# Five weight splits moved from VectorE to GpSimd, and the convolution taps dealt out anew

## The chip, the cores and the metric

The kernel runs on one core of a Trainium2 chip. The metric is the device time of one execution in microseconds (us). The engines are named as in the profile: PE is TensorE, DVE is VectorE, ACT is ScalarE, POOL is GpSimd, SP is the engine that issues the weight loads.

## The reference

A sequence of 256 tokens of width 1024 runs through a first block and then a two-layer second block. Only the head of the first block matters here:

```python
h = rmsnorm(x, norm1_g[l])
z = h @ w_in[l] + b_in[l]
glu_val, glu_gate, q, k, v, g_conv, g_attn = jnp.split(z, [c0, c1, c2, c3, c4, c5], axis=-1)

conv_out = conformer_conv(glu_val, glu_gate, conv_w[l], conv_b[l],
                          conv_ln_g[l], conv_ln_b[l], w_conv_out[l])

q = rope(q.reshape(B, S, N_Q_HEADS, HEAD_DIM), positions)
k = rope(k.reshape(B, S, N_KV_HEADS, HEAD_DIM), positions)
v = v.reshape(B, S, N_KV_HEADS, HEAD_DIM)
attn_out = swa_sink_attention(q, k, v, attn_sinks[l]) @ w_attn_o[l]

merged = jax.nn.sigmoid(g_conv) * conv_out + jax.nn.sigmoid(g_attn) * attn_out
```

`conformer_conv` forms u = val * sigmoid(gate) and runs a causal convolution of 31 taps over it, channel by channel, then a layer norm, a silu and a projection. The attention has 16 query heads and 2 key heads. Behind it come an expert layer that gathers rows of a table for each token, and the second block.

## The kernel before

Every engine has its own written-out instruction list, and semaphores order them. Weights arrive as chunks of up to 2 MB in a ring of three slots (`chunk_list`, L82). A chunk that is used at reduced precision is treated in two parts of 128x2048. For each part ScalarE rounds the raw weights to fp32r (`split_high`, L1387, instruction at L1402, counted by `hi_split`), and then the low half, raw minus high, is subtracted in place over the raw weights (`split_low`, L1821, instruction at L1824, counted by `lo_split`). TensorE waits for the low half (`wait_part`, L934) and forms three products per tile of a matrix product: high by high, high by low and low by high (`split_products`, L928).

The parts of layer -2 are the early ones. Numbers 0 to 5 belong to the GLU weights, 6 to 9 (`EARLY_Q`) to the query weights q1, and 10 (`EARLY_KV`) to kv1. Parts share four high buffers in turn (`part_slot`, L282).

TensorE's order in this stretch (from L1057): transposes of the normed input, the GLU products (the first chunk at full precision, the next six parts split), q1 in four tiles, kv1 in two, six gates, transposes of the rotated queries and keys (`wait_ge(rope_ready)`, L1083), one gate, then the attention loop (`attention`, L887) with eight more gates between the heads (`GATE_AFTER_HEAD`, L109). A head of the loop is: transpose the probabilities of head h, scores of head h + 2, values of head h - 1, and a gate after the odd heads up to 13. Products go to six PSUM banks in a fixed order (`fill_list`, L181); a bank is taken again when it was emptied.

VectorE's order (from L1984) is: for each of the eight GLU blocks, form u (L2012), subtract a low half, and run some convolution taps; subtract two further low halves with taps between; add the bias to q, k and v once they are copied out of PSUM (L2027); rotate them in two token tiles (L2036 to L2044, `rope_ready`); then taps; then the attention loop, where each of the 16 heads has two additions with a row maximum (L1801) followed by taps. What is left of the 248 taps is done in `conv_sum` (L2046), which then sums y over the channels (L2049, 3.7 us). Taps are scheduled by count alone: `conv_taps(count)` takes the next ones in a fixed order, alternating between the two oldest unfinished blocks. A tap is `y = u * w + y` on 128x256 values (L2000); both u and y lie in SBUF.

GpSimd's list (from L710) loads small tables at the start, scales one (L725), waits for head 2 of the attention to store two scratch tables to DRAM (L727 to L732), and from 268 us on issues the 256 gathers of the expert layer (L748). Each gather reads its row numbers from SBUF.

```python
TAPS_AFTER_GLU = (3, 7, 7, 7, 7, 7, 7, 4)
TAPS_BEFORE_KV, TAPS_AFTER_KV = 22, 24
TAPS_AFTER_ROPE = 34
TAPS_IN_HEAD = 8
```

Of the kernel before, what the change touches and what calls it, by code (L numbers as in the profile page):

```python
# [14 lines left out]
F32 = mybir.dt.float32  # L15
# [3 lines left out]
ALU = mybir.AluOpType  # L19
# [7 lines left out]
KD = D // P  # L27
# [81 lines left out]
GATE_AFTER_HEAD = {1: 8, 3: 9, 5: 10, 7: 11, 9: 12, 11: 13, 13: 14}  # L109
GATE_LAST = 15  # L110
CONV_TAPS = KD * TAPS
TAPS_AFTER_GLU = (3, 7, 7, 7, 7, 7, 7, 4)
TAPS_BEFORE_KV, TAPS_AFTER_KV = 22, 24
TAPS_AFTER_ROPE = 34
TAPS_IN_HEAD = 8
SCRATCH_HEAD = 2


# [111 lines left out]
EARLY = (("glu", 1), ("glu", 2), ("glu", 3), ("q1", 0), ("q1", 1), ("kv1", 0))  # L230
EARLY_GLU, EARLY_Q, EARLY_KV, EARLY_PARTS = 0, 6, 10, 11
NEARLY = 4
FEATURE_MAJOR = ("glu", "attno", "convout", "qa", "ka", "qd", "kd")
FIRST_PART = (6, 0)
FIRST_BLOCK = ("attno", "convout", "wout")
# [4 lines left out]
def part_chunk(layer, q):  # L240

    if layer == -2:
        return EARLY[q // 2], q % 2
    if layer < 0:
        return (FIRST_BLOCK[q // 4], q // 2 % 2), q % 2
    if layer == 0 and q < OUT:
        return ((("qa", "ka")[q % 2], 0), (q - 6) // 2)
    if layer == 1 and 4 <= q < 8:
        return ((("qd", "kd")[q % 2], 0), (q - 4) // 2)
    if q < OUT:  # L250
        return PROJECTIONS[layer][q // 2], q % 2
    if q < GU:
        return (OUTPUT[layer], (q - OUT) % 2), (q - OUT) // 2
    if q < DOWN:
        return ("gu%d" % layer, (q - GU) // 2), q % 2
    return ("down%d" % layer, (q - DOWN) // 2), q % 2


def part_end(layer, q):

    (name, i), side = part_chunk(layer, q)
    if name in FEATURE_MAJOR:
        return (name, i, side)
    if name == "kv1":
        return (name, i, 1)
    if layer < 0 or q < DOWN:
        return (name, i, 1) if side else None
    return (name, 1, 1) if q == LAYER_PARTS - 1 else None


PARTS = [(-2, q) for q in range(EARLY_PARTS)] + [(-1, q) for q in range(FIRST_PARTS)]
PARTS += [(layer, q) for layer in range(2) for q in range(FIRST_PART[layer], LAYER_PARTS)]
PART_NO = {p: n for n, p in enumerate(PARTS)}

PART_READ = {p: n + 1 for n, p in enumerate([p for p in PARTS if part_end(*p) is None])}

# [5 lines left out]
def part_slot(layer, q):  # L282

    if layer == -2:
        return q % NEARLY
    if layer < 0:
# [35 lines left out]
def build(nc, stream, early_query, consts, t5const, params, rows, keys_in, late_rows, x_in, positions, t5_in, rpb_in, uv, out):  # L322
    with ExitStack() as ctx:
# [3 lines left out]
        def sem(name):  # L327
            return ctx.enter_context(nc.semaphore(name))
# [160 lines left out]
        part_read = sem("part_read")  # L489
        hi_split = sem("hi_split")  # L490
        lo_split = sem("lo_split")
        h_split = sem("h_split")
        silu_done = sem("silu_done")
        gu_high = sem("gu_high")
# [92 lines left out]
        def part_of(buffer, layer, q):  # L587

            chunk, side = part_chunk(layer, q)
            w = buffer[:, CHUNK_NO[chunk] % NSLOT, :]  # L590
            if chunk[0] in FEATURE_MAJOR:
                return w.rearrange("p (k n) -> p k n", k=KD)[:, :, 256 * side:256 * side + 256]
            return w[:, 2048 * side:2048 * side + 2048].rearrange("p (k n) -> p k n", k=KD)

        def part_raw(layer, q):
            return part_of(ring, layer, q)

        def part_high(layer, q):

            if layer == -2:  # L600
                return e_hi[part_slot(layer, q)][:, :].rearrange("p (k n) -> p k n", k=KD)
            if layer < 0:
                return f_hi[part_slot(layer, q)][:, :].rearrange("p (k n) -> p k n", k=KD)
            if OUT <= q < GU:
                return o_hi[layer][q - OUT][:, :].rearrange("p (k n) -> p k n", k=KD)
            tensor = mw_hi if layer == 0 and q < OUT else w_hi
            return tensor[:, part_slot(layer, q), :].rearrange("p (k n) -> p k n", k=KD)

        def part_low(layer, q):

            return part_of(ring_lo, layer, q)
# [98 lines left out]
        def _(gp):  # L710
# [13 lines left out]
            gp.dma_start(keys.rearrange("p m n -> p (m n)"), keys_in).then_inc(keys_landed, 16)  # L724
            nc.gpsimd.tensor_scalar(rpb_pad, rpb_pad, TABLE_SCALE, None, ALU.mult).then_inc(rpb_scaled, 1)  # L725
            gp.wait_ge(rpb_scaled, 1)
            gp.wait_ge(bank_filled, FILL_NO["att1", "T", SCRATCH_HEAD] + 1)  # L727
            gp.dma_start(rpb_dram.rearrange("h r g c -> (h r) g c"),
                         rpb_pad.unsqueeze(1).to_broadcast([HEADS2 * RPB_ROWS, GRID, P])).then_inc(rpb_stored, 16)
# [46 lines left out]
        def _(pe):  # L776
# [155 lines left out]
                return nc.tensor.matmul(dst, lhsT[1], rhs[0], start=False, stop=stop)  # L932

            def wait_part(layer, q):  # L934
                pe.wait_ge(lo_split, PART_NO[layer, q] + 1)
                return [part_high(layer, q), part_low(layer, q)]

            def split_feature_major(layer, q, halves):
# [263 lines left out]
            for t in range(NT):  # L1202
                if t:
                    pe.wait_ge(sums_added, 2 * t)
                for k in range(SLOTS):
                    n = SLOTS * t + k
# [523 lines left out]
        def _(dve):  # L1730
# [8 lines left out]
            def after(n):  # L1739
                dve.wait_ge(vector_step, n)  # L1740
# [80 lines left out]
            def split_low(layer, q):  # L1821

                dve.wait_ge(hi_split, PART_NO[layer, q] + 1)
                V.tensor_tensor(part_low(layer, q), part_raw(layer, q), part_high(layer, q).bitcast(F32), ALU.subtract  # L1824
                                ).then_inc(lo_split, 1)
# [135 lines left out]
            for t in range(NT):  # L1961
                n = mark(V.tensor_scalar(angles[:, 0, t, :], c_("inv"), posf[:, t:t + 1], None, ALU.mult))
# [24 lines left out]
            def conv_taps(count):  # L1987

                for _ in range(count):
                    open_blocks = [m for m in range(block_ready[0]) if taps_done[m] < TAPS][:2]  # L1990
                    if not open_blocks:
                        return
                    turn_taken[0] += 1
                    m = open_blocks[turn_taken[0] % len(open_blocks)]
                    w = taps_done[m]
                    taps_done[m] += 1
                    src, tap = u[:, m, w:w + S], conv_w[:, m, w:w + 1]
                    if w:
                        after(tap_step[m])
                        ins = V.scalar_tensor_tensor(y[:, m, :], src, tap, y[:, m, :], ALU.mult, ALU.add)  # L2000
                    else:
                        ins = V.tensor_scalar(y[:, m, :], src, tap, par_("conv_b")[:, m:m + 1], ALU.mult, ALU.add)
                    if w == TAPS - 1:
                        ins.then_inc(conv_ready, 1)
                    else:
                        tap_step[m] = mark(ins)

            for m in range(KD):
                dve.wait_ge(sigmoid_ready, m + 1)
                name = ("glu", m // 2, m % 2)  # L2010
                b = wait_filled(dve, name)
                V.scalar_tensor_tensor(u[:, m, TAPS - 1:], b[:, 0:S], par_("b_glu")[:, m:m + 1], glu_sig[:, m, :],  # L2012
                                       ALU.add, ALU.mult).then_inc(emptied_sem(name), 1)
                wait_emptied(dve, name)
                block_ready[0] = m + 1
                split_low(-2, m + 1)
                conv_taps(TAPS_AFTER_GLU[m])
            split_low(-2, KD + 1)
            conv_taps(TAPS_BEFORE_KV)
            split_low(-2, EARLY_KV)  # L2020
            conv_taps(TAPS_AFTER_KV)
            dve.wait_ge(row_landed, 16)
            V.tensor_scalar(nsink, row_("sinks"), -1.0, None, ALU.mult)
            for t in range(NT):
# [25 lines left out]

            attention(att1, TAPS_IN_HEAD, conv_sum)

# [40 lines left out]
            for i in range(2):  # L2093
                for pair in range(2):
# [3 lines left out]
                    m = 4 * i + 2 * pair  # L2098
# [385 lines left out]
```

## Time and profile before

| | |
|---|---|
| median of 3 runs | 1610.43 us (1609.79 to 1614.58) |
| profiled execution | 1606.35 us, span on the core 1604.6 us |
| mean granted clock of TensorE | 0.98 |
| busy, share of span | PE 90%, DVE 63%, ACT 40%, POOL 20% |
| chain that ended last | PE 63%, DMA 20%, DVE 10%, ACT 4% |

The shares are averages over stages that differ. The stretch from 30 to 185 us is the first block's projections and attention; from 268 to about 945 us the gathers of the expert layer run; the rest is the second block. Times in rows count from the start of the span. In a timeline row the bracket at the end tells how long the engine was idle before the work and what released it. Matmul times are pipelined, so that a busy TensorE isn't always at its peak.

### The profile page before, as it was taken

The numbers are of one execution on the slowest core, as the hardware profiler recorded it, in microseconds if no ns is written. First come the engines' busy times: TensorE is split into PE (matmuls) and PEld (weight loads), VectorE is DVE, ScalarE is ACT, GpSimd is POOL, SyncE is SP. The second block draws the span as 40 slices with busy tenths as digits, with TensorE's granted clock in tenths as the row PEclk, the third lists the DMA queues.
The fourth block names the chain that finished last, engine by engine and source line by source line (L and its number), as shares of the span: only waits on it lengthen the run. The fifth ranks groups of instructions, "written<-read, shape, count | busy, mean of one in ns | idle before, by whom it ended". The sixth has DMA issues, their size and how long they took to land.

```text
span 1604.6 us, 16913 instructions
## 1 busy us (share of the span) xinstructions
PE 1444.3 (90%) x6102; PEld 1002.9 (63%) x6102; DVE 1016.8 (63%) x1989; ACT 646.6 (40%) x1313; POOL 314.9 (20%) x298
## 2 busy tenths in 40 slices
PE   7998898989977777787887779989999999999998
PEld 6987897745533322332333237777888879878886
DVE  6999976857767767777665543336555455565553
ACT  4423672333333334433333224454444335544442
POOL 2000001244444444444434410400000000000000
PEclk9999899999999999999999999999999999999999
DMA  7546455999999999999999955413544444255451
GB/s 295 201 168 136 120 211 206 399 406 420 413 421 420 421 419 417 414 396 421 412 411 417 420 221 194 164 54 111 204 183 184 162 179 152 89 193 201 166 201 62
DMA packets 52213, 428.59 MB, mean 267 GB/s; under 512 B 6697, under 2 KB 6841, under 8 KB 10145
## 3 DMA queue, kind: packets, MB, share of 16 engines
q0 software_dynamic: 40464, 279.18, 43.6%
q1 hardware_dynamic: 11664, 148.33, 24.3%
q8 instruction: 49, 0.80, 0.2%
q14 instruction: 36, 0.29, 0.0%
HBM read 422.49 MB, written 4.98 MB: 266 GB/s over the span
## 4 chain that ended last, share of the span: by engine, by line
PE 63%; DMA 20%; DVE 10%; ACT 4%; issue 2%; POOL 0%; SPq 0%; DVEq 0%; ACTq 0%; POOLq 0%
DMA pool<-uv,experts 19%; PE psum L930 12%; PE psum L931 12%; PE psum L932 12%; PE psum L797 11%; PE psum L1218 11%; PE psum L831 3%; DVE pool L2232 3%; DVE pool L2000 2%; PE psum L877 1%; DVE ring_lo L1824 1%; ACT diag L1660 1%; ACT xn L1310 1%; DVE att L1801 1%; ACT coef L1654 1%
## 5 line engine op out<-in xcount | busy, mean ns | idle before, releaser
L1218 PE MATMUL psum<-pool,diag 128*128 128x512 f32 x1024 | 479.1, 617 | 113.3 <-ACT diag L1660 113.2
L2232 DVE CUSTOM_DVE_ANT_0 pool<-pool,xn 128x1024 f32<-128x1024 f32 x256 | 313.4, 1226 | 195.7 <-DMA pool<-uv,experts 193.3
L1218 PEld LDWEIGHTS psum<-pool,diag 128*128 128x128 f32 x1024 | 193.2, 196 | 390.2 <-issue 210.9
L748 POOL DMA_INDIRECT pool<-uv,experts x256 | 283.9, 1109 | 512.5 <-PE psum L1218 362.7
L1824 DVE TENSOR_TENSOR ring_lo<-ring,w_hi 128x2048 fp32r<-128x2048 f32 x76 | 173.9, 2292 | 114.5 <-ACT w_hi L1402 114.5
L1650 ACT ACTIVATE acts<-dots 128x2 f32<-128x2 f32 x128 | 26.0, 203 | 369.7 <-DVE dots L2232 369.5
L1402 ACT ACTIVATE w_hi<-ring 128x2048 fp32r<-128x2048 f32 x76 | 144.4, 1908 | 65.5 <-PE psum L932 37.0
L930 PE MATMUL psum<-w_hi,h_hi 128*128 128x512 f32 x400 | 161.3, 403 | 2.5 <-DVE ring_lo L1824 0.9
L931 PE MATMUL psum<-ring_lo,h_hi 128*128 128x512 f32 x400 | 157.1, 393 | 0.0
L932 PE MATMUL psum<-w_hi,h_lo 128*128 128x512 f32 x400 | 156.1, 390 | 0.0
L797 PE MATMUL psum<-hT,ring 128*128 128x256 f32 (+1 forms) x544 | 115.5, 372 | 0.8 <-issue 0.8
L797 PEld LDWEIGHTS psum<-hT,ring 128*128 128x128 f32 x544 | 99.0, 198 | 16.2 <-issue 3.1
L2000 DVE SCALAR_TENSOR_TENSOR pool<-pool,par 128x256 f32<-128x256 f32 x240 | 98.0, 478 | 0.2
L1660 ACT ACTIVATE diag<-cst,coef 128x128 f32<-128x128 f32 x256 | 89.4, 394 | 7.7 <-PE psum L1218 3.5
L930 PEld LDWEIGHTS psum<-w_hi,h_hi 128*128 128x128 f32 x400 | 75.1, 188 | 21.4 <-issue 3.1
L932 PEld LDWEIGHTS psum<-w_hi,h_lo 128*128 128x128 f32 x400 | 75.2, 188 | 18.7
L931 PEld LDWEIGHTS psum<-ring_lo,h_hi 128*128 128x128 f32 x400 | 74.9, 187 | 15.3
L930 PE MATMUL psum<-w_hi,gu_hi 128*128 128x512 f32 x176 | 70.1, 398 | 0.0
L931 PE MATMUL psum<-ring_lo,gu_hi 128*128 128x512 f32 x176 | 69.1, 392 | 0.0
L932 PE MATMUL psum<-w_hi,gu_lo 128*128 128x512 f32 x176 | 68.7, 390 | 0.0
L1654 ACT ACTIVATE coef<-acts,gates 128x1 f32<-128x1 f32 x256 | 61.4, 287 | 4.2
L1306 ACT ACTIVATE pool<-psum 128x512 f32<-128x512 f32 (+1 forms) x47 | 23.0, 505 | 86.9 <-PE psum L797 60.4
(327 smaller groups left out, 2161.0 us busy)
## 6 DMA issues: line engine op xcount, KB each, us to landing
ring<-stream SPq DMA_DIRECT2D x65, 2048.0 KB, 7.7
pool<-uv,experts POOLq DMA_INDIRECT x256, 12.5
ring<-stream SPq DMA_DIRECT2D x3, 1024.0 KB, 4.9
t_scratch<-tab POOLq DMA_DIRECT2D x1, 2048.0 KB, 56.3
rpb_scratch<-tab POOLq DMA_DIRECT2D x1, 1792.0 KB, 22.7
ring<-stream SPq DMA_DIRECT2D x1, 1792.0 KB, 8.3
row<-rows POOLq DMA_DIRECT2D x1, 1672.0 KB, 11.4
ring<-stream SPq DMA_DIRECT2D x1, 1664.0 KB, 6.6
```

The costliest lines, as they stand in the source:

```text
L748: gp.indirect_dma_start(out=gath[:, n % NROWS, :], out_offset=None, in_=uv, in_offset=bass.IndirectOffsetOnAxis(ap=experts[:, n:n + 1], ax ...
L797: last = nc.tensor.matmul(dst, lhsT, rhs, start=(i == 0), stop=(i == len(pairs) - 1))
L930: nc.tensor.matmul(dst, lhsT[0], rhs[0], start=start, stop=False)
L931: nc.tensor.matmul(dst, lhsT[0], rhs[1], start=False, stop=False)
L932: return nc.tensor.matmul(dst, lhsT[1], rhs[0], start=False, stop=stop)
L1218: last = nc.tensor.matmul(psum[:, RB + half, :], diag[:, n % NDIAG, :], gath[:, n % NROWS, D + 512 * half:D + 512 * half + 512], start=k = ...
L1402: nc.scalar.activation(part_high(layer, q), part_raw(layer, q), ACT.Copy).then_inc(hi_split, 1)
L1654: ins = nc.scalar.activation(coef[:, b, j:j + 1], acts[:, b, j:j + 1], ACT.Copy, scale=gates[:, n:n + 1])
L1660: nc.scalar.activation(diag[:, n % NDIAG, :], ident, ACT.Copy, scale=coef[:, b, j:j + 1]).then_inc(diag_ready, 1)
L1824: V.tensor_tensor(part_low(layer, q), part_raw(layer, q), part_high(layer, q).bitcast(F32), ALU.subtract).then_inc(lo_split, 1)
L2000: ins = V.scalar_tensor_tensor(y[:, m, :], src, tap, y[:, m, :], ALU.mult, ALU.add)
L2232: ins = V.tensor_tensor_reduce(out=row_u, in0=row_u, in1=xn[:, n // SLOTS, :], scale=1.0, scalar=0.0, op0=ALU.mult, op1=ALU.add, accum_out ...
```

## The change

The five low halves of the query and kv parts (6 to 10 of layer -2) are no longer subtracted by VectorE. GpSimd does it, each once ScalarE has rounded that part, and counts them on a semaphore of its own, `pool_lo_split`, on which TensorE waits for these parts. The five stand in GpSimd's list behind the scaling of the small table and ahead of the wait for attention head 2. VectorE's low halves are numbered anew without them.

The taps are dealt out anew. After the last three GLU blocks there are 12, 12 and 9 instead of 7, 7 and 4. In place of 22 and 24 taps around the kv1 subtraction there are 56 ahead of the rotation. In each attention head there are 6 instead of 8. The 34 behind the rotation stay.

```diff
--- before.py
+++ after.py
@@ -109,10 +109,10 @@
 GATE_AFTER_HEAD = {1: 8, 3: 9, 5: 10, 7: 11, 9: 12, 11: 13, 13: 14}
 GATE_LAST = 15
 CONV_TAPS = KD * TAPS
-TAPS_AFTER_GLU = (3, 7, 7, 7, 7, 7, 7, 4)
-TAPS_BEFORE_KV, TAPS_AFTER_KV = 22, 24
+TAPS_AFTER_GLU = (3, 7, 7, 7, 7, 12, 12, 9)
+TAPS_BEFORE_ROPE = 56
 TAPS_AFTER_ROPE = 34
-TAPS_IN_HEAD = 8
+TAPS_IN_HEAD = 6
 SCRATCH_HEAD = 2
 
 
@@ -230,6 +230,7 @@
 EARLY = (("glu", 1), ("glu", 2), ("glu", 3), ("q1", 0), ("q1", 1), ("kv1", 0))
 EARLY_GLU, EARLY_Q, EARLY_KV, EARLY_PARTS = 0, 6, 10, 11
 NEARLY = 4
+POOL_LOWS = [(-2, q) for q in range(EARLY_Q, EARLY_PARTS)]
 FEATURE_MAJOR = ("glu", "attno", "convout", "qa", "ka", "qd", "kd")
 FIRST_PART = (6, 0)
 FIRST_BLOCK = ("attno", "convout", "wout")
@@ -271,6 +272,7 @@
 PARTS = [(-2, q) for q in range(EARLY_PARTS)] + [(-1, q) for q in range(FIRST_PARTS)]
 PARTS += [(layer, q) for layer in range(2) for q in range(FIRST_PART[layer], LAYER_PARTS)]
 PART_NO = {p: n for n, p in enumerate(PARTS)}
+VECTOR_LOW_NO = {p: n for n, p in enumerate(p for p in PARTS if p not in POOL_LOWS)}
 
 PART_READ = {p: n + 1 for n, p in enumerate([p for p in PARTS if part_end(*p) is None])}
 
@@ -489,6 +491,7 @@
         part_read = sem("part_read")
         hi_split = sem("hi_split")
         lo_split = sem("lo_split")
+        pool_lo_split = sem("pool_lo_split")
         h_split = sem("h_split")
         silu_done = sem("silu_done")
         gu_high = sem("gu_high")
@@ -724,6 +727,10 @@
             gp.dma_start(keys.rearrange("p m n -> p (m n)"), keys_in).then_inc(keys_landed, 16)
             nc.gpsimd.tensor_scalar(rpb_pad, rpb_pad, TABLE_SCALE, None, ALU.mult).then_inc(rpb_scaled, 1)
             gp.wait_ge(rpb_scaled, 1)
+            for p in POOL_LOWS:
+                gp.wait_ge(hi_split, PART_NO[p] + 1)
+                nc.gpsimd.tensor_tensor(part_low(*p), part_raw(*p), part_high(*p).bitcast(F32), ALU.subtract
+                                        ).then_inc(pool_lo_split, 1)
             gp.wait_ge(bank_filled, FILL_NO["att1", "T", SCRATCH_HEAD] + 1)
             gp.dma_start(rpb_dram.rearrange("h r g c -> (h r) g c"),
                          rpb_pad.unsqueeze(1).to_broadcast([HEADS2 * RPB_ROWS, GRID, P])).then_inc(rpb_stored, 16)
@@ -932,7 +939,10 @@
                 return nc.tensor.matmul(dst, lhsT[1], rhs[0], start=False, stop=stop)
 
             def wait_part(layer, q):
-                pe.wait_ge(lo_split, PART_NO[layer, q] + 1)
+                if (layer, q) in POOL_LOWS:
+                    pe.wait_ge(pool_lo_split, POOL_LOWS.index((layer, q)) + 1)
+                else:
+                    pe.wait_ge(lo_split, VECTOR_LOW_NO[layer, q] + 1)
                 return [part_high(layer, q), part_low(layer, q)]
 
             def split_feature_major(layer, q, halves):
@@ -2013,12 +2023,10 @@
                                        ALU.add, ALU.mult).then_inc(emptied_sem(name), 1)
                 wait_emptied(dve, name)
                 block_ready[0] = m + 1
-                split_low(-2, m + 1)
+                if m + 1 < EARLY_Q:
+                    split_low(-2, m + 1)
                 conv_taps(TAPS_AFTER_GLU[m])
-            split_low(-2, KD + 1)
-            conv_taps(TAPS_BEFORE_KV)
-            split_low(-2, EARLY_KV)
-            conv_taps(TAPS_AFTER_KV)
+            conv_taps(TAPS_BEFORE_ROPE)
             dve.wait_ge(row_landed, 16)
             V.tensor_scalar(nsink, row_("sinks"), -1.0, None, ALU.mult)
             for t in range(NT):
```

## Rows read from the trace of the kernel before

**Rows 1.** Chain of waits, 0 to 300 us: start us, us, what.

```profile
112.09 2.18 PE psum L831 x20
114.28 3.46 PE psum L797 x16
117.73 0.67 PE psum L877 x4
118.42 0.35 DVE att L1801
...
119.19 3.17 DVE pool L2000 x8
```

**Rows 2.** Windows, from:to: length, PE, PEld, DVE, ACT, POOL busy, PEclk, DMA share, GB/s.

```profile
131.80:139.50 7.70, 6.93 (x42) 6.23 (x42) 7.70 (x25) 3.12 (x12) 1.51 (x2) 1.00 0.80 156
...
150.36:153.77 3.41, 3.41 (x11) 2.87 (x11) 3.41 (x12) 0.97 (x5) 0.00 (x0) 0.50 0.51 53
```

**Rows 3.** Waits of TensorE, 91 to 180 us: us in total, times, longest.

```profile
PE psum L831 <- ACT att L1356: 4.9, 6, 1.4
PE psum L797 <- ACT att L1306: 1.5, 1, 1.5
PE psum L797 <- DVE att L1787: 0.5, 1, 0.5
```

**Rows 4.** Timeline, VectorE: start us, us, engine line op out<-in xcount.

```profile
54.54 2.29 DVE L1824 TENSOR_TENSOR ring_lo<-ring,e_hi 128x2048 fp32r<-128x2048 f32 x1 [0.20 <-ACT e_hi L1402]
56.75 2.85 DVE L2000 SCALAR_TENSOR_TENSOR pool<-pool,par 128x256 f32<-128x256 f32 x7
...
92.27 2.81 DVE L2027 TENSOR_TENSOR pool<-pool,row 128x2560 f32<-128x2560 f32 x1
...
99.38 0.36 DVE L2043 COPY pool<-pool 128x128 f32<-128x128 f32 x2
...
104.19 9.98 DVE L2000 SCALAR_TENSOR_TENSOR pool<-pool,par 128x256 f32<-128x256 f32 x25
...
122.95 3.25 DVE L2000 SCALAR_TENSOR_TENSOR pool<-pool,par 128x256 f32<-128x256 f32 x8
```

**Rows 5.** Timeline, ScalarE, 40 to 140 us, same columns.

```profile
52.53 1.91 ACT L1402 ACTIVATE e_hi<-ring 128x2048 fp32r<-128x2048 f32 x1
...
58.25 1.91 ACT L1402 ACTIVATE e_hi<-ring 128x2048 fp32r<-128x2048 f32 x1
63.53 0.47 ACT L1519 ACTIVATE pool<-psum,par 128x256 f32<-128x256 f32 x1 [3.37 <-PE psum L932]
63.90 3.71 ACT L1402 ACTIVATE e_hi<-ring 128x2048 fp32r<-128x2048 f32 x2
69.10 0.60 ACT L1306 ACTIVATE pool<-psum 128x512 f32<-128x512 f32 x1 [1.49 <-PE psum L932]
...
75.14 1.91 ACT L1402 ACTIVATE e_hi<-ring 128x2048 fp32r<-128x2048 f32 x1
...
91.41 0.39 ACT L1306 ACTIVATE pool<-psum 128x256 f32<-128x256 f32 x1 [2.45 <-PE psum L932]
```

**Rows 6.** Timeline, GpSimd, 1000 to 1604 us, same columns.

```profile
1033.13 6.68 POOL L771 TENSOR_TENSOR tab<-tab,cst 128x3072 f32<-128x3072 f32 x1 [1.06 <-DMA tab<-rpb_scratch]
```

**Rows 7.** Timelines of VectorE and GpSimd at 342 and 651 us, same columns.

```profile
341.97 1.23 DVE L2232 CUSTOM_DVE_ANT_0 pool<-pool,xn 128x1024 f32<-128x1024 f32 x1 [1.37 <-DMA pool<-uv,experts]
...
342.08 1.93 POOL L748 DMA_INDIRECT pool<-uv,experts  x1 [6.79 <-PE psum L1218]
344.32 0.94 POOL L748 DMA_INDIRECT pool<-uv,experts  x1 [0.30 <-issue]
...
650.81 1.22 DVE L2232 CUSTOM_DVE_ANT_0 pool<-pool,xn 128x1024 f32<-128x1024 f32 x1
...
651.95 1.22 DVE L2232 CUSTOM_DVE_ANT_0 pool<-pool,xn 128x1024 f32<-128x1024 f32 x1
...
651.32 1.53 POOL L748 DMA_INDIRECT pool<-uv,experts  x1 [0.30 <-issue]
```

## The prediction

> **What bounds the kernel now.** I read the chain of waits first, for the stretch that the change touches (54 to 185 us). The chain follows back what released each piece of work. Before the attention loop it is on TensorE: the transposes of the rotated queries at 112.09, a gate of 3.46 us, and the first scores at 117.73. From there it is on VectorE's convolution taps inside the loop, one group of eight per head, the first at 119.19 [rows 1], the next at 122.95 [rows 4]. A pair of heads takes 7.70 us, 3.85 a head, and the busy times of that window show the slack under the bound: VectorE is busy for all of 7.70 us, TensorE for 6.93 [rows 2]. TensorE's own waits between 91 and 180 us come to 4.9 + 1.5 + 0.5 = 6.9 us [rows 3]. So from 118 us on VectorE time is worth wall time, up to about 7 us; before 112 us it is covered. The cover is readable: the rotation of the first token tile is ready at 99.38 + 0.36 = 99.7 us [rows 4], and TensorE asks for it at 112.1 [rows 1], a slack of 12.4 us.
>
> **What is taken from VectorE.** Five subtractions of 128x2048, each 2.29 us long with the next instruction 2.21 us behind its start [rows 4], make 5 x 2.21 = 11.05 us. A tap costs (9.98 - 0.08) / 25 = 0.396 us [rows 4]. Up to the rotation the new lists hold 3 + 7 + 7 + 7 + 7 + 12 + 12 + 9 + 56 = 120 taps against 49 + 46 = 95, so 25 more, or 9.9 us. If nothing else happened, the rotation would start 1.15 us sooner than at 92.27, but its last input is copied at 91.41 + 0.39 = 91.8 us [rows 5]; nothing is won there. The attention loop then holds 248 - 154 = 94 taps instead of 119, and the pace of a head on VectorE falls from 3.85 to 3.85 - 2 x 0.396 = 3.06 us. A pair would need 6.1 us, less than TensorE's 6.93, so TensorE takes over as the bound. The gain in the loop is therefore not 9.9 us but TensorE's 6.9 us of waits, plus at most the 1.7 us lost while the clock stood at 0.50 (1.2 instead of 2.4 GHz) for 3.41 us from 150.36, just after TensorE's wait of 1.5 us [rows 2, 3]: 7 to 8.6 us, say 7.5.
>
> **What GpSimd gets.** Its only two-input operation in this trace took 6.68 us for 3072 elements a partition [rows 6]; by length, 2048 take 6.68 x 2/3 = 4.45 us, five of them 22.3 us. The high halves end at 52.53 + 1.91 = 54.4, 60.2, 65.8, 67.6 and 77.05 us [rows 5]. The lows would be ready at about 59, 64.8, 70.4, 74.9 and 81.7. TensorE needs them in turn. Its last GLU fill ends at 63.5 (ScalarE's sigmoid follows at 63.53) and one query tile takes 69.10 - 63.53 = 5.6 us, the time to the first copy of one [rows 5]. So it needs the first low from 63.5, the second half a tile later (66.3), the third after two tiles (74.6), the fourth at 77.4 and the fifth after four tiles (85.8). The tightest margin is 66.3 - 64.8 = 1.5 us. So by duration alone no product waits. On GpSimd's queue the five stand ahead of the two scratch stores; those wait for a head of the attention anyway, so nothing is delayed by them. The new signal replaces an old one in each wait of TensorE; that costs nothing by itself. VectorE's own count of lows skips these five and later waits count alike.
>
> **The unknown cost: do the two engines run side by side?** The low halves read two SBUF tensors, and every tap but the first of a block also reads two (u and y). In this trace VectorE ran nothing during GpSimd's one two-input operation, so that price isn't shown directly. The nearest rows are GpSimd's gathers, which read their row numbers from SBUF. One that starts at 342.08 during a VectorE operation with two SBUF inputs (341.97 to 343.20) takes 1.93 us, ending 0.81 us after it; the gather behind it takes 0.94 [rows 7]. At 651.32 the same: it ends at 652.85, 0.82 us after the operation that ended at 652.03, though the next such operation had begun back to back at 651.95 [rows 7]. In all, 52 of the 256 gathers take over 1.3 us, and each of them ends 0.81 to 0.82 us behind the end of a VectorE operation with two SBUF inputs. I read two things in it. The two engines don't share that read: one waits for the whole instruction of the other. And GpSimd gets its turn between two VectorE instructions, even with VectorE back to back. For a gather the read is tiny and VectorE loses nothing; a subtraction reads for all its 4.45 us.
>
> The bounds for VectorE's loss are then 0 (its operations pass GpSimd's) and 5 x 4.45 = 22.3 us (it stands still during each); a loss that goes beyond is excluded, as GpSimd does nothing else then. A gain is excluded too. I take 22.3, by the gathers, which are the nearest rows. The Trainium skill (SBUF — State Buffer, section "Who interferes with whom") states this for both directions: a VectorE instruction with two SBUF inputs contends with a GpSimd instruction that reads SBUF, and whoever is first keeps the shared interface for its whole instruction. By the gathers the trace agrees for GpSimd's half; VectorE's half no row here shows. Without that half the sum would be the -7.5 us of the first rival.
>
> **The sum.** VectorE reaches the rotation at 92.27 - 11.05 + 9.9 + 22.3 = 113.4 us instead of 92.27. The first tile is ready 7.5 us later at 120.9, the second at about 125.4, where TensorE asked at 112.1: the slack of 12.4 us is gone and TensorE stands for about 9 us. VectorE's 34 taps after the rotation (34 x 0.396 = 13.5 us) put its first head at 138.9 instead of 118.42 us [rows 1]: +20.5 us. The loop then gives back 7.5. TensorE has by then done the gate that before kept it from the first turn until 117.73 + 0.67 + 3.46 = 121.9 [rows 1]; the exponentials still stand between, so of the 3.46 us I count 1.5 as given back. +20.5 - 7.5 - 1.5 = +11.5 us. TensorE's new stands, about 9 us before 121 and several more before 141, are longer than the wait before the clock fell at 150.36 [rows 2]; a 3.41 us stretch at half clock inside the loop costs 1.7 us, one of them may be new: 0 to +3, I take +0.5. Forecast +12 us. All behind the loop (mean, output products, gathers) hangs on its end and shifts with it. The profiled execution took 1606.35 us (span 1604.6), 4.1 below the median of the runs, 1610.43; I add the 12 to each: about 1618.4 for a run like the profiled one, 1622.4 for the median.
>
> **The rivals.**
> First, no interference on VectorE: only GpSimd waits, at most one tap (0.4 us) per subtraction, inside the 1.5 us margin. For it: no VectorE operation in the trace is seen to be held up. Against it: one that reads the same way as the gathers are held up by should be held in turn. It gives -7.5: 1603.
> Second, the engines alternate within an instruction. GpSimd reads two elements where VectorE reads one of the second tensor, so VectorE might lose about half of the time, 11 us: it reaches its first head 11 - 1.2 = 10 us late, the loop and the first turn give 9 back: about +1, 1611; with a loss of 17 us +6. Against it is that the gathers wait to the full end of the operation.
> Third, a late part: GpSimd is put off by back-to-back taps and TensorE waits for the low half of the second query part, 1.5 us of margin. It decides once GpSimd loses over 1.5 us in two turns; its price before 91 us vanishes under VectorE's lag if that exists, and is at most 2 to 4 us alone. It is a small addition rather than a case. That the change doesn't do what it says (five subtractions on GpSimd) I see no way for; the order of taps is the same list cut elsewhere.
>
> **How the numbers follow.** Full block 0.68, sharing 0.16, no interference 0.14, anything else 0.02. The full block spans +6 (GpSimd holds the read for 3.6 us of its 4.45 only, so 4.3 us less, and the loop gives all of 8.6) to +18 (two more half-clock stretches and a late part): 1616 to 1629. With sharing, down to 1609; what is left out below is the case without interference. Range 1609 to 1630. A measurement of this kernel can tell 0.3%, 4.8 us, from no change. Faster: no interference, 0.14. Same: most of sharing, 0.16. Slower: 0.70.
>
> **What would show it.** In the changed profile the taps between 54 and 82 us should stand in gaps of 4.4 us, or show durations of over 4 us, at each GpSimd subtraction; the rotation should start near 113 us, TensorE wait about 9 us from 112 for the transposes, the first head of VectorE stand near 139, and the pace of a pair of heads be near 6.9 us. If the taps keep their 0.396 us pace beside GpSimd and the rotation starts at 91.8, the first rival holds and the loop ends some 8 us sooner. If GpSimd's subtractions take far more than 4.5 us, the engines share.

## The result and the profile after

| | before | after |
|---|---|---|
| median | 1609.79 us (7 runs, 1604.36 to 1614.58) | 1621.43 us (7 runs, 1617.61 to 1627.04) |
| profiled execution | 1606.35 us | 1617.61 us |

The ratio is 1.0066, 95% interval 1.005 to 1.0083: the change makes the kernel 11.6 us slower. The page of the changed kernel gives the span and the shares of the chain that ended last:

```profile
span 1615.7 us, 16913 instructions
...
PE 57%; DMA 21%; DVE 15%; ACT 5%; issue 2%; POOL 1%; SPq 0%; DVEq 0%; ACTq 0%; POOLq 0%
```

VectorE's part of the chain has gone from 10 to 15%, TensorE's from 63 to 57%. Next the timeline of VectorE (start us, us, engine line op out<-in xcount); the taps are at L2010 now, the bias ahead of the rotation at L2035:

```profile
52.23 22.32 DVE L2010 SCALAR_TENSOR_TENSOR pool<-pool,par 128x256 f32<-128x256 f32 x12
...
74.99 9.12 DVE L2010 SCALAR_TENSOR_TENSOR pool<-pool,par 128x256 f32<-128x256 f32 x12
...
110.20 2.82 DVE L2035 TENSOR_TENSOR pool<-pool,row 128x2560 f32<-128x2560 f32 x1
...
117.32 0.36 DVE L2051 COPY pool<-pool 128x128 f32<-128x128 f32 x2
...
52.63 4.83 DVE L2010 SCALAR_TENSOR_TENSOR pool<-pool,par 128x256 f32<-128x256 f32 x1
...
68.51 4.86 DVE L2010 SCALAR_TENSOR_TENSOR pool<-pool,par 128x256 f32<-128x256 f32 x1
```

Twelve taps take 22.32 us, where 12 x 0.396 = 4.75 is their price, and the next twelve 9.12. Within them single taps of the same size are recorded with 4.83 and 4.86 us. There are five such taps in all, 24.1 us together instead of 5 x 0.48. GpSimd's timeline shows what they stood for:

```profile
52.32 4.86 POOL L732 TENSOR_TENSOR ring_lo<-ring,e_hi 128x2048 fp32r<-128x2048 f32 x1 [22.41 <-ACT e_hi L1412]
57.97 4.78 POOL L732 TENSOR_TENSOR ring_lo<-ring,e_hi 128x2048 fp32r<-128x2048 f32 x1 [0.78 <-ACT e_hi L1412]
63.62 9.47 POOL L732 TENSOR_TENSOR ring_lo<-ring,e_hi 128x2048 fp32r<-128x2048 f32 x2 [0.87 <-ACT e_hi L1412]
74.85 4.61 POOL L732 TENSOR_TENSOR ring_lo<-ring,e_hi 128x2048 fp32r<-128x2048 f32 x1 [1.77 <-ACT e_hi L1412]
```

GpSimd's subtraction starts at 52.32, VectorE's tap at 52.63 ends at 57.46, 0.28 us behind the end of the subtraction at 57.18. The pair at 63.62 is two instructions, and one tap (68.51) stands for the second. Four of the five subtractions start as ScalarE's rounding of that part ends, the fourth as the third ends. Two rows of the rounding:

```profile
50.26 1.91 ACT L1412 ACTIVATE e_hi<-ring 128x2048 fp32r<-128x2048 f32 x1
...
55.98 1.91 ACT L1412 ACTIVATE e_hi<-ring 128x2048 fp32r<-128x2048 f32 x1
```

The rounding of the first of the five parts starts at 50.26, in the kernel before at 52.53 [rows 5]: ahead of the change this execution happened to be 2.3 us quicker. I therefore count lags from that row, in every kernel. The rotation starts 110.20 - 50.26 = 59.9 us behind it instead of 92.27 - 52.53 = 39.7 [rows 4, 5], 20.2 us later. TensorE's waits between 91 and 190 us (in total, times, longest) answer to [rows 3]:

```profile
PE psum L838 <- DVE pool L2051: 10.5, 2, 7.9
PE psum L838 <- ACT att L1366: 4.3, 3, 2.8
PE psum L804 <- DVE att L1797: 0.5, 1, 0.5
```

The 10.5 us for the rotation are new. 2.8 us of the 4.3 are the wait for the first head, so that inside the loop little is left of the 6.9 us. The chain of waits answers to [rows 1]. First heads are at 135.80, last ones at 186.33, the subtraction of the mean at 194.08:

```profile
135.80 0.40 DVE att L1811
...
150.19 4.12 PE psum L804 x22
...
156.90 4.12 PE psum L804 x22
...
163.62 4.12 PE psum L804 x22
...
186.33 0.40 DVE att L1811
...
194.08 2.29 DVE pool L2070
```

and the matching rows of the kernel before:

```profile
118.78 0.40 DVE att L1801
...
178.40 0.40 DVE att L1801
...
184.96 2.30 DVE pool L2062
```

The loop takes 186.33 - 135.80 = 50.5 us instead of 178.40 - 118.78 = 59.6, so it gives back 9.1 us. Up to 169 us the chain runs over TensorE, and a pair of heads takes 156.90 - 150.19 = 6.71 us. At the mean the lag is (194.08 - 50.26) - (184.96 - 52.53) = 11.4 us. The two spans differ by 1615.7 - 1604.6 = 11.1: the lag of 11.4, less the head start of 2.3, and 2.0 us that come behind the mean. That last part, from the mean to the end, takes 1418.7 to 1426.5 us in the profiled executions of all the kernels here, in no order that follows from their edits. So the lag of 11.4 is what the change does up to the mean, and its nearness to the 11.6 of the medians is in part luck. Busy times by window show the clock (columns as in [rows 2]):

```profile
113.65:127.30 13.65, 7.00 (x26) 6.15 (x27) 13.51 (x30) 3.57 (x6) 0.00 (x0) 0.50 0.00 0
...
150.20:156.90 6.70, 6.70 (x44) 6.14 (x44) 6.11 (x21) 2.97 (x12) 0.88 (x1) 1.00 0.87 168
```

From 113.65 on, while TensorE waits for the rotation, the granted clock is 0.50 for 13.65 us, and at 150.2 it is 1.00, with TensorE busy all of a pair's 6.7 us.

### The profile page after: what moved, and what is told of

Same layout as the page of the kernel before. It is cut to its first block, busy times and chain, and to the rows that moved or that the text cites. A ratio compares the mean times of both kernels' runs of the same rounds, so it can differ in the third digit from the quotient of the medians.

```text
span 1615.7 us, 16913 instructions
## 1 busy us (share of the span) xinstructions
PE 1443.6 (89%) x6102; PEld 1003.1 (62%) x6102; DVE 1027.8 (64%) x1984; ACT 646.4 (40%) x1313; POOL 337.4 (21%) x303
## 3 DMA queue, kind: packets, MB, share of 16 engines
q1 hardware_dynamic: 11664, 148.33, 24.1%
## 4 chain that ended last, share of the span: by engine, by line
PE 57%; DMA 21%; DVE 15%; ACT 5%; issue 2%; POOL 1%; SPq 0%; DVEq 0%; ACTq 0%; POOLq 0%
DMA pool<-uv,experts 19%; PE psum L937 11%; PE psum L938 11%; PE psum L939 11%; PE psum L804 10%; PE psum L1228 10%; DVE pool L2010 6%; DVE pool L2240 3%; PE psum L838 2%; PE psum L884 2%; DVE ring_lo L1834 1%; DMA ring<-stream 1%; ACT diag L1670 1%; ACT xn L1320 1%; POOL pool L755 1%
## 5 line engine op out<-in xcount | busy, mean ns | idle before, releaser
L2010 DVE SCALAR_TENSOR_TENSOR pool<-pool,par 128x256 f32<-128x256 f32 x240 | 119.7, 570 | 0.3
L939 PEld LDWEIGHTS psum<-w_hi,h_lo 128*128 128x128 f32 x400 | 75.2, 188 | 18.5
## 6 DMA issues: line engine op xcount, KB each, us to landing
row<-rows POOLq DMA_DIRECT2D x1, 1672.0 KB, 11.1
```

## The experiments

Each experiment stands beside its own runs of the kernel before, so that figure differs a little from one to the next.

**Nobody subtracts.** This puts a number on what is at stake: VectorE relieved, GpSimd idle.

```diff
-            for p in POOL_LOWS:
-                gp.wait_ge(hi_split, PART_NO[p] + 1)
-                nc.gpsimd.tensor_tensor(part_low(*p), part_raw(*p), part_high(*p).bitcast(F32), ALU.subtract
-                                        ).then_inc(pool_lo_split, 1)
...
-                    pe.wait_ge(pool_lo_split, POOL_LOWS.index((layer, q)) + 1)
+                    pe.wait_ge(hi_split, PART_NO[layer, q] + 1)
+                    return [part_high(layer, q), part_high(layer, q)]
```

> Nobody computes the five low halves (the products take the high half in their place, so that part of the computation is left out); TensorE waits for the high halves; all else as in the change. It is the world in which GpSimd's work costs VectorE nothing. Theory and the first rival alike: rotation at 91.8, first head at 118.4, the loop at TensorE's pace, 6.9 us a pair: -7.5 us against before, -19 against the changed kernel, of which GpSimd's share is all. If it comes out near the changed kernel, GpSimd's subtractions are not what costs.

Measured: 1602.09 us against 1611.72 before, ratio 0.9939 (0.9925 to 0.9952), -9.6 us. GpSimd's five instructions alone are thus worth 9.6 + 11.6, some 21 us, against the changed kernel. The gain is larger than the 7.5 expected. TensorE's waits from 91 to 172 us:

```profile
PE psum L834 <- ACT att L1363: 0.8, 2, 0.4
PE psum L800 <- DVE att L1794: 0.5, 1, 0.5
```

1.3 us instead of 6.9, which is the expected part. The rest is the pace: 6.71 us a pair as above, while I had taken the 6.93 us of busy time in [rows 2] for TensorE's floor. Nor is there a stretch at half clock in the loop, where the kernel before has 3.41 us at 0.50 [rows 2] (a window of it, columns as there):

```profile
118.00:172.00 54.00, 52.78 (x324) 47.30 (x323) 52.38 (x165) 25.04 (x92) 2.86 (x2) 1.00 0.62 138
```

From first to last head the loop takes 49.1 us against 59.6, so it gives back 10.5.

**The new deal of taps alone.**

```diff
-TAPS_AFTER_GLU = (3, 7, 7, 7, 7, 7, 7, 4)
-TAPS_BEFORE_KV, TAPS_AFTER_KV = 22, 24
+TAPS_AFTER_GLU = (3, 7, 7, 7, 7, 12, 12, 9)
+TAPS_BEFORE_KV, TAPS_AFTER_KV = 22, 34
...
-TAPS_IN_HEAD = 8
+TAPS_IN_HEAD = 6
```

> The taps dealt as in the change (56 + 9 + 12 + 12 ahead of the rotation, 6 in a head), all low halves on VectorE as before. Theory: VectorE reaches the rotation 9.9 us later (102.2), the first tile is ready at 109.6, inside TensorE's slack of 12.4 us, the second a little late; the first head comes 9.9 us later, the loop then goes at TensorE's pace and gives back 7 to 8.6 us and the first turn 1.5: 0 to +1.5 us against before. Rival (the new deal itself is what costs): +10 us.

Measured: 1611.43 against 1611.72, ratio 1.0004 (0.999 to 1.0017). By itself the deal costs nothing that the times can tell: VectorE's first head comes 8.6 us later, and the loop, 51.1 us long, gives back 8.5.

**The lows on GpSimd alone**, with the taps as before.

```diff
-TAPS_AFTER_GLU = (3, 7, 7, 7, 7, 12, 12, 9)
-TAPS_BEFORE_ROPE = 56
+TAPS_AFTER_GLU = (3, 7, 7, 7, 7, 7, 7, 4)
+TAPS_BEFORE_ROPE = 46
...
-TAPS_IN_HEAD = 6
+TAPS_IN_HEAD = 8
```

> The five low halves on GpSimd as in the change, but the taps dealt as before (46 ahead of the rotation, 8 in each head). Theory (VectorE stands still during each GpSimd subtraction): VectorE loses 22.3 us to the stands and is rid of 11.05, so everything on it comes 11 us later: rotation near 103, first head near 129.5, loop at 3.85 us a head as before. TensorE's wait for the rotation nearly vanishes (the first tile at 110.8 is inside the 112.1), yet the time is the same as the changed kernel's: +11 us against before. Rival (it is the new deal of taps, which puts 10 us of taps ahead of the rotation, that costs): without it the time is that of before or better, 0 to -1 us. Rival (engines side by side at no cost): -7 us or so.

Measured: 1618.15 against 1611.72, ratio 1.004 (1.0027 to 1.0054), +6.4 us. The rival that blamed the deal of taps falls, since the loss is there without it, and so does the one without interference. But 11 us was too much. Five taps stand as in the changed kernel, 21.4 us net, so 10.3 behind the 11.05 saved. VectorE's wait of 0.84 us ahead of its first head is used up, so its first head comes 9.0 us later, and at the mean the lag is 8.3. The rest of the way down to 6.4 lies behind the mean, where executions differ by more than that.

**The same two kernels again, and one between.** Because the first two results left 5 us between them, I ran the changed kernel, the one with the lows alone, and one more side by side. The third keeps 6 taps a head and moves 25 taps behind the rotation:

```diff
-TAPS_BEFORE_ROPE = 56
-TAPS_AFTER_ROPE = 34
+TAPS_BEFORE_ROPE = 31
+TAPS_AFTER_ROPE = 59
```

> The change with 25 of the taps moved from ahead of the rotation to behind it (31 and 59 instead of 56 and 34); the loop keeps 6 a head. Theory (what counts is how much VectorE has to do before its first head, not when the rotation is ready): the rotation starts near 100.3, TensorE's 10.5 us of waiting for it is gone, it waits as long for the first head instead, which stays at about +19 us, and the time is that of the changed kernel, +10 to +12 us against before. Rival (TensorE's wait for the rotation is a cost of its own, with the clock that falls behind it): 3 to 8 us below the changed kernel.

> The changed kernel as it is, to stand beside the other two on one chip: 1.0066 of before, within 1.005 to 1.0083.

> The first experiment's kernel again (lows on GpSimd, taps dealt as before), beside the changed one: it had come out at 1.0040 where 1.0066 was measured for the change. If the new deal costs something of its own once VectorE is late, it is again 3 to 5 us below the changed kernel; if the gap was chance, they are within 2 us.

Measured, against 1609.96 before: taps behind the rotation 1621.05 us, 1.0072 (1.0052 to 1.0092); the changed kernel 1621.94, 1.0067 (1.0048 to 1.0086); the lows alone 1618.62, 1.0048 (1.0029 to 1.0066). TensorE's waits from 91 to 190 us with the taps behind the rotation:

```profile
PE psum L838 <- ACT att L1366: 16.0, 2, 15.2
PE psum L838 <- DVE pool L2051: 1.7, 1, 1.7
```

The wait for the rotation is down from 10.5 to 1.7 us and the time is the same: TensorE waits for the first head instead, 15.2 us in one piece, and VectorE comes to that head as late as in the changed kernel, 85.2 us behind the first rounding. So the wait for the rotation, the most visible new wait of the changed profile, is not what costs; what counts is how late VectorE comes to its first head. Between the changed kernel and the lows alone there are 3.3 us this time and 5.2 (of before's level) the first; the intervals overlap in both. The traces, one of each run, say more. Lags against the kernel before, in us, counted from the first rounding:

| | rotation | first head | length of the loop | mean |
|---|---|---|---|---|
| before | 0 | 0 | 59.6 | 0 |
| changed | 20.2 | 19.3 | 50.5 | 11.4 |
| changed, again | 20.2 | 19.3 | 51.4 | 12.3 |
| taps behind the rotation | 10.3 | 19.3 | 51.0 | 11.9 |
| lows alone | 9.9 | 9.0 | 59.6 | 8.3 |
| lows alone, again | 9.3 | 8.4 | 59.3 | 7.3 |
| deal alone | 9.5 | 8.6 | 51.1 | 1.3 |
| nobody subtracts | -0.5 | -0.1 | 49.1 | -9.4 |

At the mean the changed kernel is 3.1 and 4.9 us behind the lows alone. So once VectorE is late the deal does cost, as far as two pairs of traces can show it: it puts the first head 10.3 and 10.9 us back, the loop returns 9.1 and 7.9, and the four taps that the new deal leaves for behind the last head put the sum over y 1.9 us back. Of the changed kernel's 11 to 12 us, 7 to 8 are thus the subtractions on GpSimd, and the rest comes from the deal together with them.

**Cut in four.** Is the port kept for an instruction, or are elements shared?

```diff
-                nc.gpsimd.tensor_tensor(part_low(*p), part_raw(*p), part_high(*p).bitcast(F32), ALU.subtract
-                                        ).then_inc(pool_lo_split, 1)
+                for c in range(4):
+                    k = slice(2 * c, 2 * c + 2)
+                    ins = nc.gpsimd.tensor_tensor(part_low(*p)[:, k, :], part_raw(*p)[:, k, :],
+                                                  part_high(*p).bitcast(F32)[:, k, :], ALU.subtract)
+                ins.then_inc(pool_lo_split, 1)
```

> Each GpSimd subtraction cut in four of 128x512, one behind the other. Theory (the port is held for an instruction, and the other engine gets its turn between two): instead of five taps of 4.84 us there are up to twenty of 1.2 to 1.7 us, a normal tap or none between them, and the sum of the stands is the same 22 us plus GpSimd's fixed cost of 20 instructions; GpSimd finishes each part later, by up to 4 x 0.4 us, and TensorE may wait for the second part. Time: that of the changed kernel within 3 us, so +11 to +14 against before. Rival (they share element by element): taps all stretched by the same factor, no matter how the work is cut.

One piece and its tap, VectorE's timeline first, then GpSimd's:

```profile
56.20 1.50 DVE L2013 SCALAR_TENSOR_TENSOR pool<-pool,par 128x256 f32<-128x256 f32 x1
...
55.96 1.46 POOL L734 TENSOR_TENSOR ring_lo<-ring,e_hi 128x512 fp32r<-128x512 f32 x1
```

Twenty taps stand, nineteen of them for about 1.51 us (one that came late for 1.00), exactly one for each piece: the engines take turns by instruction. The sum of the stands is 19 x 1.03 + 0.5 = 20.1 us, close to the 21.8 of the whole instructions. A quarter takes 1.44 us from start to start, and four of them 5.8 where one whole takes 4.6, because 0.40 us of each turn are the tap that runs in between. Time 1620.02 against 1611.72, 1.005 (1.0035 to 1.0065), +8.3: less than the +11 to +14 expected, and not to be told from the changed kernel's.

**What must GpSimd do to be in the way?** First it only writes:

```diff
-                nc.gpsimd.tensor_tensor(part_low(*p), part_raw(*p), part_high(*p).bitcast(F32), ALU.subtract
-                                        ).then_inc(pool_lo_split, 1)
+                nc.gpsimd.memset(part_low(*p).bitcast(F32), 0.0).then_inc(pool_lo_split, 1)
```

> In place of each subtraction GpSimd only writes zeros over the low half (same size, no SBUF input), so the low halves are left out of these products. Theory (what collides is the read of the second input): VectorE's taps keep their 0.396 us pace beside it, the rotation starts near 91.8 and the time is that without the subtractions, -7.5 us against before. Rival (any access of GpSimd to SBUF shuts VectorE out): the taps stand for the length of each memset, 5 x 1.5 to 2.5 us = 7 to 12 us, and the time is within 5 us of before.

The taps from 50 to 85 us (L2009 there: count, min/median/max ns), and one of GpSimd's writes:

```profile
L2009 DVE SCALAR_TENSOR_TENSOR pool<-pool,par x79: 465/473/486, 50.7 to 85.0; 128x256 f32<-128x256 f32 x79
...
54.06 1.82 POOL L732 MEMSET ring_lo<- 128x2048 f32 x1 [22.38 <-ACT e_hi L1411]
```

No tap with two SBUF inputs is longer than 486 ns beside writes of 1.82 us. Time 1600.16 against 1610.42, 0.9939 (0.9923 to 0.9956), the same ratio as with nothing on GpSimd. But the writes do hold up one instruction. The first tap of a block is another form, `tensor_scalar` with one SBUF input (L2011 there), which alone takes 0.40 us. The one of them that met a write, from 65.37 to 67.18, took 1.58 us and ended 0.14 us behind it:

```profile
65.74 1.58 DVE L2011 TENSOR_SCALAR pool<-pool,par 128x256 f32<-128x256 f32 x1
```

What sets this form apart comes out further below.

Then it reads one tensor:

```diff
-                nc.gpsimd.tensor_tensor(part_low(*p), part_raw(*p), part_high(*p).bitcast(F32), ALU.subtract
+                nc.gpsimd.tensor_scalar(part_low(*p), part_high(*p).bitcast(F32), 0.001, None, ALU.mult
                                         ).then_inc(pool_lo_split, 1)
```

> In place of each subtraction GpSimd scales the high half by 0.001 into the low half: one SBUF input instead of two, so these low halves are not the true ones. Theory (a read is enough): at each such instruction one tap stands until it ends, whatever its length (1.8 to 2.5 us if one input costs half of two), 5 x 2 = 10 us in sum. Rival (two inputs on both sides are needed for a collision): no tap is longer than 0.5 us.

VectorE's tap and GpSimd's instruction:

```profile
54.78 3.86 DVE L2010 SCALAR_TENSOR_TENSOR pool<-pool,par 128x256 f32<-128x256 f32 x1
...
54.60 5.50 POOL L732 TENSOR_SCALAR ring_lo<-e_hi 128x2048 fp32r<-128x2048 f32 x1 [22.75 <-ACT e_hi L1412]
```

Five taps stand again, so one input is enough. But the length was not what I expected: the one-input form takes 5.4 to 5.65 us, more than the subtraction, and VectorE is let in at about 58.64 - 0.48 = 58.2, 1.9 us ahead of the recorded end of 60.10. The stands sum to 15.9 us. One run, 1620.13 against 1610.42.

**What must VectorE do to be shut out?** First its taps get one SBUF input:

```diff
-                        ins = V.scalar_tensor_tensor(y[:, m, :], src, tap, y[:, m, :], ALU.mult, ALU.add)
+                        ins = V.tensor_scalar(y[:, m, :], src, tap, par_("conv_b")[:, m:m + 1], ALU.mult, ALU.add)
```

> The change as it is, but every tap is y = u * w + b (one SBUF input, y is not accumulated, so the convolution is left out): the same count of instructions on the same sizes. Theory: VectorE needs GpSimd's port only for a second SBUF input, so no tap is longer than 0.5 us beside a subtraction, and GpSimd's subtractions take 4.45 us without the 0.2 to 0.4 us of waiting. Rival (any VectorE access to SBUF is shut out): five taps of 4.8 us as in the changed kernel.

```profile
54.68 4.71 DVE L2010 TENSOR_SCALAR pool<-pool,par 128x256 f32<-128x256 f32 x1
```

My expectation failed: five taps stand for 4.7 us, though they read a single tensor. (Time of the one run: 1610.64 against 1610.42. It isn't to be compared with the changed kernel's, as these taps also run quicker, one in 0.32 us instead of 0.396.) What sets this form apart shows in the kernel before, in the groups of VectorE's instructions from 900 to 1300 us (count, then busy us and mean ns):

```profile
L1831 DVE SCALAR_TENSOR_TENSOR x<-x,small,row 128x1024 f32<-128x1024 f32 x1 | 1.3, 1284 | 0.0
...
L1838 DVE TENSOR_SCALAR xn<-x,small 128x1024 f32<-128x1024 f32 x1 | 0.8, 752 | 0.0
```

Both work on 128x1024. The form with one SBUF tensor takes about 750 ns, that with two 1284: the difference of 0.53 us is about half of 1024 elements at the 1.0 ns an element that lies between a subtraction of 2048 (2.29 us) and a tap of 256 (0.48). So I read it as taking two elements at a time, through both ports. The Trainium skill says so (VectorE: DVE Perf Modes, section "Mode 2×_2P"): in that mode each of the two read ports fetches one half of the same tensor, and it works for SBUF only. The trace agrees with its halved time. So "one input" was the wrong test. It takes a tap with one SBUF input that doesn't run at the doubled rate:

```diff
+            from_psum = [True]
+            still = psum[:, RB + 1, 0:S]
+            link(V.memset(still, 0.5))
...
-                        ins = V.scalar_tensor_tensor(y[:, m, :], src, tap, y[:, m, :], ALU.mult, ALU.add)
+                        ins = V.scalar_tensor_tensor(y[:, m, :], still if from_psum[0] else src, tap, y[:, m, :], ALU.mult, ALU.add)
```

> The change, but every tap ahead of the attention loop is y = p * w + y with p a fixed block of PSUM instead of u, so the convolution is left out; y is the only SBUF input and the instruction is the same kind as the one that forms u. The run with y = u * w + b had shown stands of 4.7 us for taps with one SBUF input, at the pace of 0.32 us. Theory (VectorE uses the shared read port for a second SBUF input, or for a single one that it reads two elements at a time, and for nothing else): no tap longer than 0.5 us beside GpSimd's subtractions, which take 4.6 us; rotation near 91.5, time about 10 us below before. Rival (any read of SBUF by VectorE is shut out): five taps of 4.7 to 4.9 us, rotation near 110.

The taps (count, min/median/max ns) and one of GpSimd's subtractions:

```profile
L2013 DVE SCALAR_TENSOR_TENSOR pool<-psum,par,pool x70: 469/472/484, 49.9 to 84.8; 128x256 f32<-128x256 f32 x70
...
52.45 4.63 POOL L732 TENSOR_TENSOR ring_lo<-ring,e_hi 128x2048 fp32r<-128x2048 f32 x1 [22.40 <-ACT e_hi L1412]
```

None of these taps is longer than 484 ns beside true subtractions of 4.63 us. The edit leaves the first tap of each block as it was, and the two of those that met a subtraction do stand, in the same trace:

```profile
63.95 4.57 DVE L2015 TENSOR_SCALAR pool<-pool,par 128x256 f32<-128x256 f32 x1
...
71.19 1.97 DVE L2015 TENSOR_SCALAR pool<-pool,par 128x256 f32<-128x256 f32 x1
```

So one trace shows both: the doubled form shut out, the form with an input from PSUM let through. Time of the one run: 1597.61 against 1609.96. The work on GpSimd is that of the change, and these taps are the same kind of instruction and the same size on VectorE, only without the second SBUF input. At the mean this kernel is 143.8 - 125.3 = 18.5 us ahead of the changed one, both counted from the first rounding.

**A version that beats both.** VectorE must be relieved without GpSimd. Three of the five parts (kv1 and the second query chunk) go at full precision from the raw weights, as the gates do, and need no halves at all:

```diff
-TAPS_AFTER_GLU = (3, 7, 7, 7, 7, 7, 7, 4)
-TAPS_BEFORE_KV, TAPS_AFTER_KV = 22, 24
-TAPS_AFTER_ROPE = 34
-TAPS_IN_HEAD = 8
+TAPS_AFTER_GLU = (3, 7, 7, 7, 7, 7, 7, 9)
+TAPS_BEFORE_ROPE = 66
+TAPS_AFTER_ROPE = 37
+TAPS_IN_HEAD = 6
...
-EARLY_GLU, EARLY_Q, EARLY_KV, EARLY_PARTS = 0, 6, 10, 11
+EARLY_GLU, EARLY_Q, EARLY_PARTS = 0, 6, 8
...
+            w = wait_chunk(pe, ("q1", 1))[:, 0:4096].rearrange("p (k n) -> p k n", k=KD)
+            token_major("q1", 1, w, hT, KD, 512)
+            token_major_chunks("kv1", 1, hT, 256)
```

> A way to relieve VectorE without GpSimd: the kv1 weights and the second query chunk (three of the five parts) are multiplied at full precision from the raw weights, as the gates are, so these parts need no high and no low half; low halves of the other two stay on VectorE, taps dealt to match (9 after the last GLU block, 66 ahead of the rotation, 37 behind it, 6 in a head). VectorE is rid of 3 x 2.21 = 6.6 us. TensorE pays for it: a full-precision product of 256 columns takes 3.46 / 8 = 0.43 us against 3 x 0.118 = 0.355, so two kv tiles cost +1.2 and two query tiles +2.6, in all +3.9 us. The loop gives back 7 to 8.6 us of waits: -3 to -4.7 us against before. Rival (TensorE's slack in the loop is already used up by latencies): 0 to +4 us.

Its chain of waits from 60 to 200 us, and a window of the loop:

```profile
117.86 3.46 PE psum L797 x16
...
128.63 4.12 PE psum L797 x22
...
135.34 4.12 PE psum L797 x22
...
178.57 2.26 DVE pool L2053
...
122.00:172.00 50.00, 49.18 (x301) 44.28 (x301) 48.39 (x159) 23.08 (x83) 2.86 (x2) 1.00 0.62 134
```

Measured: 1600.22 against 1610.42, ratio 0.9938 (0.9924 to 0.9951), -10.2 us, more than twice the gain expected. The price was right: the gate ahead of the loop starts at 117.86 instead of 114.28 [rows 1], +3.6 us. The return was set too small: most pairs of the loop take TensorE's 6.71 us, and the granted clock is 1.00 through it, where the kernel before had a stretch at 0.50 [rows 2]. At the mean it is 178.57 against 184.96, 6.4 us less, and the two profiled executions differ by 1604.6 - 1597.3 = 7.3 us in all. The other 2.9 of the 10.2 us between the medians these two traces don't show, and what they are stays open.

## Why the prediction was right, and where it was off

**The unknown cost** was the step that decided, and it held. Five stands of 4.45 us were to cost 22.3; measured are 24.1 - 5 x 0.478 = 21.8 us. What I had read in the gathers' waits, that one engine waits for the other's whole instruction and that GpSimd gets its turn between two of VectorE's, is borne out by the pieces: one tap stands for each instruction, whatever its length. The Trainium skill's rule (SBUF — State Buffer, section "Who interferes with whom") speaks of both directions, and the changed trace now agrees in the one that no row of before had shown, with 4.83 us for a tap of 0.48. The same section says that an instruction of GpSimd that only writes doesn't disturb VectorE's second input; the run with writes agrees, with 0.486 us at most for a tap with two SBUF inputs.

**GpSimd's durations**: 4.61 to 4.63 us undisturbed, not 4.45. Between this and the 6.68 us for 3072 elements [rows 6] lie 2.0 ns an element, which would leave a fixed part of some 0.5 us that scaling by length had missed; the two instructions differ in more than length, so that is an estimate. A stand came to 21.8 / 5 = 4.36 us, a little less than the instruction it stood for. The two errors cancel in part, so that the 22.3 came so close is some luck. No product waited for a low half, as said.

**The rotation and TensorE's wait**: +20.2 us for +21.1, and 10.5 us of waiting for about 9. As a step this held, but the experiment with the taps behind the rotation shows that it carries no cost of its own. In the sum it stood only as a station, and the first head is what counts: (135.80 - 50.26) - (118.78 - 52.53) = +19.3 us, forecast +20.5.

**The loop's return** was mis-sized. Where nothing stands on VectorE it is 10.5 us, for 7.5 forecast: I had taken TensorE's busy time of 6.93 us a pair as its floor, and it is 6.71. In the changed kernel 9.1 us come back, against 7.5 + 1.5 - 0.5 = 8.5 for the loop, the gate done in advance and the clock together.

**Small terms**: the 1.5 us for the gate and the 0.5 for the clock can't be seen apart. Two half-clock stretches came, 13.65 us from 113.65 and 6.83 us from 137.54, and TensorE was busy in 7.0 and 5.8 us of them. The first lies ahead of the first head, where VectorE is what holds up the work; the second lies inside the loop. The loops with 6 taps a head take 49.1 us where they have no half clock (nothing subtracted) and 50.5 to 51.4 where they have some (the changed kernel twice, and with the taps behind the rotation), so the clock was worth perhaps 1 to 2 us rather than 0.5; no run separates it from the rest. I left out that the last head now has four taps ahead of the sum over y, and the lag grows again by 1.2 us between the last head and the mean. These errors went both ways: forecast +12, at the mean +11.4, measured +11.6. The mechanism was right, and the last few tenths are luck.

**The new deal** had no term of its own. That it costs 3 to 5 us more once VectorE is late is contained in the steps above (all of its 9.9 us ahead of the loop counted, only part of it given back), but the prediction didn't set it apart from the subtractions.

**The rivals**: no interference falls by the stands. The gain that it promised is about what nothing on GpSimd gives (7.5 us forecast, 9.6 measured). Sharing by elements falls by the pieces. A late part didn't occur; the second low ended at 57.97 + 4.78 = 62.75.

## What to carry to other kernels

Work moved from a full VectorE to GpSimd is not relief if both read SBUF through the shared port: a subtraction that cost VectorE 2.2 us cost it 4.4 when GpSimd did it. Before such a move, list what VectorE runs at that time. Beside GpSimd's subtractions, operations with two SBUF inputs and the doubled ones with one are shut out; those with one input from PSUM and one from SBUF are not. GpSimd instructions that only write leave those with two SBUF inputs alone, but the doubled one that met such a write stood for 1.58 us. The longest new wait in a profile (10.5 us for the rotation) need not be the cost: move the work that it waits for, and see whether the time follows.

## What the runs showed of the hardware that I had not expected

A one-input operation of VectorE can be shut out as well as one with two (4.71 us for a tap of 0.41), when it runs at the doubled rate, and even by a GpSimd instruction that only writes (1.58 us for a tap of 0.40, seen once). GpSimd's one-input scaling of 128x2048 fp32 takes 5.4 to 5.65 us, longer than its two-input subtraction at 4.63, and lets VectorE in 1.9 us before its recorded end. The order is strict by turns: with both engines back to back, one tap runs between two GpSimd instructions. And 10.2 us, as much as with nothing on GpSimd (9.6), were gained by dropping the split on three parts, at a price of 3.6 us on TensorE; the traces show 7.3 us of them.
